# Roots of the last row tiles on ScalarE, the last tile in three column pieces, and output projections placed at other items

**Profiler page.** One profiled execution on the slowest core, in us unless ns is written; L12 is line 12 of the kernel. 1 busy time (PEld: TensorE's weight loads), 2 busy tenths in 40 slices (PEclk: granted clock), 3 DMA queues, 4 the chain that ended last, 5 costly groups with the idle time before them and its releaser, 6 DMA issues.

```text
span 1208.8 us, 18674 instructions; the slowest of 8 cores (1200.7 to 1208.8 us)
## 1 busy us (share of the span) xinstructions
PE 1177.4 (97%) x6822; PEld 618.6 (51%) x6822; DVE 552.1 (46%) x860; ACT 195.8 (16%) x354; POOL 152.7 (13%) x215
## 2 busy tenths in 40 slices
PE   7999999999999999999999999998999999999996
PEld 5444444466666544445655444443444466666442
DVE  1121227743222386447688755675135432222565
ACT  1111110011111000321522123122100011111000
POOL 1111111110000011001111021121101100000011
PEclk9999999999999999999999999999999999999998
DMA  9999975469444235795789978587933374441131
GB/s 156 138 152 164 171 118 132 114 143 155 71 81 77 60 110 150 123 235 107 154 185 201 159 154 158 103 201 167 192 79 105 88 158 70 73 79 24 70 113 64
DMA packets 83290, 152.83 MB, mean 126 GB/s; under 512 B 40032, under 2 KB 42720, under 8 KB 83184
## 3 DMA queue, kind: packets, MB, share of 16 engines
q0 software_dynamic: 26736, 73.97, 38.8%
q1 hardware_dynamic: 56464, 77.66, 23.8%
HBM read 189.45 MB, written 28.64 MB: 180 GB/s over the span
## 4 chain that ended last, share of the span: by engine, by line
PE 84%; DVE 6%; DMA 5%; issue 3%; ACT 1%; POOL 1%; DVEq 0%; SPq 0%; ACTq 0%; POOLq 0%
PE ps L571 53%; PE ps L555 28%; PE ps L802 2%; DMA sb_xT<-xpq 2%; DMA sb_RH<-uscr 1%; DVE sb_stt L486 1%; DMA sb_xT<-sb_xb 1%; DVE sb_xq L501 1%; DVE sb_xq L476 1%; DMA uscr<-sb_RH 1%; DVE sb_xq L508 1%; DVE sb_xq L480 1%; ACT sb_sg L590 0%; DVE sb_sttc L929 0%; DVE sb_RH L592 0%
## 5 line engine op out<-in xcount | busy, mean ns | idle before, releaser
L571 PE MATMUL ps<-sb_xT,sb_ring 128*128 128x347 bf16 (+3 forms) x4384 | 770.0, 337 | 13.3 <-DVE sb_RH L592 4.6
L571 PEld LDWEIGHTS ps<-sb_xT,sb_ring 128*128 128x128 bf16 x4384 | 427.0, 98 | 346.3 <-issue 27.7
L592 DVE TENSOR_TENSOR sb_RH<-sb_sg,ps 128x347 bf16<-128x347 f32 (+3 forms) x224 | 129.3, 578 | 454.1 <-ACT sb_sg L590 450.8
L555 PE MATMUL ps<-sb_RW,sb_RH 128*128 128x512 bf16 x1408 | 305.1, 379 | 0.6 <-DVE sb_xq L480 0.6
L555 PEld LDWEIGHTS ps<-sb_RW,sb_RH 128*128 128x128 bf16 x1408 | 137.5, 98 | 167.1 <-issue 1.9
L590 ACT ACTIVATE sb_sg<-ps 128x347 f32<-128x347 f32 (+3 forms) x224 | 113.6, 508 | 629.4 <-PE ps L571 620.3
L459 POOL TENSOR_TENSOR sb_mv<-sb_mv,sb_neghalf 128x1 f32<-128x1 f32 (+1 forms) x51 | 59.8, 1173 | 478.9 <-DVE sb_mv L457 478.9
L476 DVE SCALAR_TENSOR_TENSOR sb_xq<-sb_xq,ps 128x1024 f32<-128x1024 f32 (+2 forms) x52 | 62.2, 1197 | 91.4 <-PE ps L555 84.1
L399 POOL DMA_DIRECT2D sb_ring<-wgu x87 | 47.4, 545 | 414.4 <-PE ps L571 414.0
L508 DVE SCALAR_TENSOR_TENSOR sb_xq<-sb_xq,sb_mv,sb_lnb 128x1024 f32<-128x1024 f32 (+1 forms) x50 | 64.2, 1284 | 12.2 <-POOL sb_mv L459 7.7
L486 DVE BATCH_NORM_STATS2 sb_stt<-sb_xq 128x6 f32<-128x512 f32 (+1 forms) x102 | 65.5, 683 | 3.7
(11 more groups left out here) (64 smaller groups left out, 275.7 us busy)
## 6 DMA issues: line engine op xcount, KB each, us to landing
sb_ring<-wgu POOLq DMA_DIRECT2D x87, 512.0 KB, 6.8
xk<-sb_xq SPq DMA_DIRECT2D x32, 512.0 KB, 4.6
sb_xq<-xk SPq DMA_DIRECT2D x32, 512.0 KB, 6.2
sb_RW<-wd POOLq DMA_DIRECT2D x22, 512.0 KB, 10.7
sb_RH<-uscr SPq DMA_DIRECT2D x32, 263.0 KB, 8.0
sb_xq<-xp SPq DMA_DIRECT2D x16, 512.0 KB, 5.2
sb_ring<-win POOLq DMA_DIRECT2D x16, 512.0 KB, 5.9
yp<-sb_xq SPq DMA_DIRECT2D x15, 512.0 KB, 2.9
```

What stands on the lines that cost most here:

```text
L555: ins = e.matmul(ps[:n, bank(yb + h)], lhsT=lhs(f), rhs=rhs(f, h), start=(f == 0), stop=(f == nk - 1))
L571: ins = e.matmul(out, lhsT=ring[:, slot, cw:cw + 128], rhs=xT_rhs(b, k, tok0, n), start=(k == 0), stop=(k == KC - 1))
L592: P.op("dve", lambda e: e.tensor_tensor(out=hT[:, f, tok0:tok0 + n], in0=sg[:, p_ % 2, :n], in1=ps[:, bu * 512: bu * 512 + n], op=ALU.mult ...
```

**Old kernel.**

| what | value |
|---|---|
| time, median of 3 runs | 1206.21 us (1205.71 to 1211.1) |
| profiled execution, its own time | 1210.41 us |
| its span, slowest core (2) | 1208.8 us |
| spans of the eight cores | 1200.7 to 1208.8 us |
| mean granted TensorE clock by core | 0.994 to 0.997 |
| TensorE busy | 1177.4 us (97%) |
| VectorE busy | 552.1 us (46%) |
| ScalarE busy | 195.8 us (16%) |
| GpSimd busy | 152.7 us (13%) |

**Reference program.**

```python
def causal_depthwise(ctx, new, w): # depthwise causal convolution over time, width w.shape[0]
    ...

def swiglu(x, w_gate, w_up, w_down):
    return (jax.nn.silu(x @ w_gate) * (x @ w_up)) @ w_down

def token_mixers(h, ctx_a, ctx_b, w_in, b_in, w_dw_a, b_dw_a, ln_conv_g, ln_conv_b, w_dw_b, w_o, b_o):
    z = h @ w_in + b_in                                    # (B, T, D_IN)
    a_val, a_gate, g_b, g_c, b_val = jnp.split(...)
    u = a_val * jax.nn.sigmoid(a_gate)                     # group A: width-31 convolution
    ua, new_ctx_a = causal_depthwise(ctx_a, u, w_dw_a)
    ua = jax.nn.silu(layer_norm(ua + b_dw_a, ln_conv_g, ln_conv_b))
    v = g_c * b_val                                        # group B: width-3 convolution
    vb, new_ctx_b = causal_depthwise(ctx_b, v, w_dw_b)
    ub = g_b * vb
    out = jnp.concatenate([ua, ub], axis=-1) @ w_o + b_o   # shared output projection
    return out, new_ctx_a, new_ctx_b

def trunk_layer(x, ...):
    x = layer_norm(ALPHA * x + 0.5 * swiglu(x, f1_wg, f1_wu, f1_wd), ln_f1_g, ln_f1_b)
    m, new_a, new_b = token_mixers(x, ...)
    x = layer_norm(ALPHA * x + m, ln_mix_g, ln_mix_b)
    x = layer_norm(ALPHA * x + 0.5 * swiglu(x, f2_wg, f2_wu, f2_wd), ln_f2_g, ln_f2_b)
    return x, new_a, new_b
```

**Change tried.** The roots of the last four row tiles are computed on ScalarE (Sqrt with the bias 4 EPS) and inverted on VectorE behind the gain; an activation with Sqrt is issued once after the last hidden product. The last tile is computed in pieces of 512, 384 and 128 columns, with statistics of three pieces. The output projections of block 0 move from items 10, 12, 15, 17, 21, 23, 27, 29 to 8, 10, 12, 15, 18, 21, 24, 27; those of block 1 from 14 to 21 and 23 to 13, 14, 16, 17, 19, 20, 22, 23, 25, with the cast three items behind in place of two; the weight loads behind them move one or two items.

```diff
--- before.py
+++ after.py
@@ -256,6 +256,7 @@
         cs = sb("cs", [128, 3, DA], BF16)
         sg = sb("sg", [128, 2, 512], F32)
         stt = sb("stt", [128, 2, 2, 6], F32)
+        stt3 = sb("stt3", [128, 3, 6], F32)
         mv = sb("mv", [128, 2, 8], F32)
         sttc = sb("sttc", [128, 2, 6], F32)
         mvc = sb("mvc", [128, 2, 8], F32)
@@ -344,7 +345,8 @@
         P.op("act", lambda e: e.activation(out=dummy[0:2, 4:5], in_=dummy[0:2, 0:1], func=AF.Silu), reads=["dummy"],
              writes=["dummy2"])
         P.op("dve", lambda e: e.memset(halo[:], 0.0), writes=[("haloA", c) for c in range(4)] + [("haloB", c) for c in range(4)])
-        P.op("dve", lambda e: e.memset(neghalf[:], -0.5), writes=["neghalf"])
+        P.op("dve", lambda e: e.memset(neghalf[:, 0:1], -0.5), writes=["neghalf"])
+        P.op("dve", lambda e: e.memset(neghalf[:, 1:2], 4.0 * EPS), writes=["eps4"])
 
         state = {"up": 0, "xq": 0, "xb": 0, "ln": 0, "fetched": 0, "used": 0, "done": 0}
 
@@ -486,14 +488,23 @@
             P.op("dve", lambda e: e.bn_stats(out=stt[:n, sl, h, :], in_=xq[:n, s_, h * 512:(h + 1) * 512]),
                  reads=[("xq", s_)], writes=[("stt", sl, h)])
 
-        def ln_stats(c, eps, bn=True):
+        def ln_stats(c, eps, bn=True, on_act=False):
             s_, n, sl = c["s"], c["n"], c["sl"]
             if bn:
                 bn_half(c, 0)
                 bn_half(c, 1)
-            P.op("dve", lambda e: e.bn_aggr(out=mv[:n, sl, 0:2], in_=stt[:n, sl, :, :].rearrange("p a b -> p (a b)")),
+            P.op("dve", lambda e: e.bn_aggr(out=mv[:n, sl, 0:2], in_=stt[:n, sl, 0:2, :].rearrange("p a b -> p (a b)")),
                  reads=[("stt", sl, 0), ("stt", sl, 1)], writes=[("mv", sl)])
-            rstd_a(n, sl, eps, mv, "")
+            if on_act:
+                P.op("act", lambda e: e.activation(out=mv[:n, sl, 4:5], in_=mv[:n, sl, 1:2], func=AF.Sqrt, bias=neghalf[:n, 1:2]),
+                     reads=[("mv", sl), "eps4"], writes=[("mv1", sl)])
+            else:
+                rstd_a(n, sl, eps, mv, "")
+
+        def invert(c):
+            n, sl = c["n"], c["sl"]
+            P.op("dve", lambda e: e.reciprocal(out=mv[:n, sl, 2:3], in_=mv[:n, sl, 4:5]), reads=[("mv1", sl)],
+                 writes=[("mv2", sl)])
 
         def ln_gain(c, h0=0, h1=2, slot=0):
             s_, n, sl = c["s"], c["n"], c["sl"]
@@ -644,6 +655,9 @@
         def d_phase(b, which, pre, last):
             tl = d_order(b)
             got = dict(enumerate(pre))
+            if last and b == 1:
+                P.op("act", lambda e: e.activation(out=dummy[0:2, 4:5], in_=dummy[0:2, 0:1], func=AF.Sqrt),
+                     reads=["dummy"] + [("hT", NFC - 1, g0) for (g0, _) in groups_of(1)], writes=["dummy2"])
             for pos, (t, tok0, n) in enumerate(tl):
                 yb = 4 + 2 * (pos % 2)
                 end = last and b == 1 and pos == len(tl) - 1
@@ -652,13 +666,28 @@
                 lhs = lambda f, tok0=tok0, n=n: hT[:, f, tok0:tok0 + n]
                 rhs = lambda f, h: wd[:, f, h * 512:(h + 1) * 512]
                 if end:
-                    for h in range(2):
-                        P.op("pe", lambda e, h=h: row_matmuls(e, n, yb, NFC, lhs, rhs, (h,)), reads=rd, writes=pst(yb + h))
-                        ln_z(c, yb, 2.0 * ALPHA, h, h + 1)
-                        bn_half(c, h)
-                    ln_stats(c, 4.0 * EPS, False)
+                    c["sl"] = state["ln"] % 2
+                    sl, s_ = c["sl"], c["s"]
+                    for j, (a, m, bk) in enumerate(((0, 512, yb), (512, 384, yb + 1), (896, 128, 0))):
+                        def pe(e, a=a, m=m, bk=bk):
+                            ins = None
+                            for f in range(NFC):
+                                ins = e.matmul(ps[:, bk * 512:bk * 512 + m], lhsT=lhs(f), rhs=wd[:, f, a:a + m], start=(f == 0),
+                                               stop=(f == NFC - 1))
+                            return ins
+                        P.op("pe", pe, reads=rd, writes=pst(bk))
+                        P.op("dve", lambda e, a=a, m=m, bk=bk: e.scalar_tensor_tensor(
+                            out=xq[:, s_, a:a + m], in0=xq[:, s_, a:a + m], scalar=2.0 * ALPHA, in1=ps[:, bk * 512:bk * 512 + m],
+                            op0=ALU.mult, op1=ALU.add), reads=[("xq", s_)] + list(pst(bk)), writes=[("xq", s_)])
+                        P.op("dve", lambda e, a=a, m=m, j=j: e.bn_stats(out=stt3[:, j, :], in_=xq[:, s_, a:a + m]),
+                             reads=[("xq", s_)], writes=[("stt3", j)])
+                    P.op("dve", lambda e: e.bn_aggr(out=mv[:, sl, 0:2], in_=stt3[:].rearrange("p a b -> p (a b)")),
+                         reads=[("stt3", j) for j in range(3)], writes=[("mv", sl)])
+                    P.op("act", lambda e: e.activation(out=mv[:, sl, 4:5], in_=mv[:, sl, 1:2], func=AF.Sqrt, bias=neghalf[:, 1:2]),
+                         reads=[("mv", sl), "eps4"], writes=[("mv1", sl)])
                     dst = yp[b * BLK + tok0: b * BLK + tok0 + n, :]
                     ln_gain(c, 0, 1, 2)
+                    invert(c)
                     ln_gain(c, 1, 2, 2)
                     for h in range(2):
                         co = slice(h * 512, h * 512 + 512)
@@ -677,12 +706,16 @@
                     P.op("pe", lambda e, n=n, yb=yb, lhs=lhs, rhs=rhs: row_matmuls(e, n, yb, NFC, lhs, rhs), reads=rd,
                          writes=pst(yb, 2))
 
-                def one(c=c, yb=yb):
+                root = last and b == 1 and pos >= len(tl) - 4
+
+                def one(c=c, yb=yb, root=root):
                     ln_z(c, yb, 2.0 * ALPHA)
-                    ln_stats(c, 4.0 * EPS)
-
-                def two(c=c):
+                    ln_stats(c, 4.0 * EPS, on_act=root)
+
+                def two(c=c, root=root):
                     ln_gain(c, slot=2 if last else 0)
+                    if root:
+                        invert(c)
 
                 def three(c=c):
                     if last:
@@ -1181,7 +1214,7 @@
         main = a_items(1, [(c, g) for c in range(4) for g in range(3)])
         main += b_items(1, 12, sides)
         spread_s1(sides, range(11), st[1:])
-        spread_s3(sides, 0, [10, 12, 15, 17, 21, 23, 27, 29], (4,), (7,), 6, 3)
+        spread_s3(sides, 0, [8, 10, 12, 15, 18, 21, 24, 27], (4,), (7,), 6, 3)
         spread(sides, [6, 9], [lambda: rep_in(0), lambda: rep_in(1)])
         spread_conv(sides, [14, 15, 20, 21, 26, 27, 34, 35], (6,), 35)
         run(main, sides)
@@ -1189,10 +1222,10 @@
 
         sides = {}
         spread_s1(sides, range(2, 15), s1_steps(1))
-        spread_s3(sides, 1, list(range(14, 22)) + [23], (4,), (6, 7))
+        spread_s3(sides, 1, [13, 14, 16, 17, 19, 20, 22, 23, 25], (4,), (6, 7), 4, 3)
         spread(sides, [25], [out_steps])
         spread(sides, [14, 36], [lambda: load_ln(4, 2), lambda: load_ln(5, 1)])
-        spread(sides, [2, 4, 6, 8, 10, 26, 28, 30, 33, 36, 39],
+        spread(sides, [2, 4, 6, 8, 10, 28, 30, 32, 34, 37, 40],
                [(lambda i=i: load_wd(1, i)) for i in (0, 1, 2, 3, 9, 4, 5, 6, 7, 8, 10)])
         spread(sides, [41], [lambda: pre.update(x=d_loads(0, 1, 3))])
         state["other"] = True
```

**Outcome.** New time over old: 0.9927, so faster.

The changed kernel takes 1198.22 us (median of 5 runs, 1196.67 to 1201.22) against 1206.66 us (1205.71 to 1211.1) for the kernel before: the ratio is 0.9927, interval 0.9903 to 0.995. That is 8.4 us faster (by the interval 6.0 to 11.7 us), where 3.8 us were forecast. Executions in the slow state, 2.5% to 19% longer with a lower granted clock on one die, are left out of all times and ratios in this document.

What follows compares the result with a forecast made beforehand. The prediction took TensorE as the bound, so only its idle time could be won. Its terms 1.0 + 1.5 + 0.5 + 0.8 sum to 3.8 us (0.3%), giving 1202.4 us, range 1198.5 to 1207.

Steps and rivals of the forecast that it cites:

- The root leaves GpSimd, but it was hidden behind the gain already.: Program's end: moving the root off GpSimd was counted as nothing; the dropped addition (0.15 us) and the added reciprocal cancel.
- Counted 1.5 us of the waits for the gated product and 0.5 us of the waits for the projection's eviction.: Block 1: gaps between projection pairs and a later cast save 1.5 us behind the 16-row tile, 0.5 us of eviction waits.
- The wait for the transposed tile goes, counted 1 us.: Block 0's last projection moves from item 29 to 27, removing a 2.54 us wait; 1 us on the slowest cores' median.
- Counted 0.8 us for the last tile in three pieces.: Program's end: a 128-column last piece shortens the last half's eviction and statistics (0.69 us each); 0.8 us gained.
- The way to the other side: block 0's new places delay VectorE's queue, 5 us slower.: Block 0's projections from item 8, among layer-norm transposes: TensorE waits some 5 us more than saved, 1208 to 1212; slower 0.10.

**Why the prediction was wrong, and where it was right.**

The main cause of the 8.4 us is in two places. The end of the program no longer waits for GpSimd's closing DRAIN: 3.5 us on every core. This is shown by the kernel before with the roots alone moved to ScalarE (its end came 2.4 us instead of 5.9 behind VectorE's last instruction) and by the changed kernel with one power, which nobody reads, put back on GpSimd (5.4 us). And block 0's second feed-forward lost 5.0 us of waits on cores that waited for no transfer (193.1 to 188.1 us). This is shown by the kernel before with only block 1's projections moved and their casts one item later: 188.4 us on six of eight cores. With 0.75 us from the last tile that is 9.3 us for a typical core; the measured 8.4 us is the slowest core's, and its interval of 6.0 to 11.7 us holds both.

**"The root leaves GpSimd, but it was hidden behind the gain already."** The prediction gave this part of the change nothing, and this step failed. For VectorE's path it is right: with the roots alone on ScalarE, VectorE's last instruction ended 0.1 us sooner. But it followed the chain of waits only, and that ends with VectorE. Between VectorE's last instruction and the end of the span lay 5.9 us, while the last stores landed about 2 us after their issue; nothing in the prediction asked what filled the rest. It was GpSimd's DRAIN, 8.65 us from the issue of its last instruction, and the change moved that instruction from 8.9 to 40.7 us before the end. The Trainium skill, in "VectorE: DVE Perf Modes", section "The DRAIN you can't avoid", gives about 12 ns on all five engines for the DRAINs of the runtime's own preamble and postamble. Those that count here stand on the kernel's line 188, where its block ends, so the figure doesn't cover them, and the trace has 7 ns on SyncE, 1.4 us on VectorE and 8.3 to 9.2 us on GpSimd.

**Counted 1.5 us of the waits for the gated product and 0.5 us of the waits for the projection's eviction.** The mechanism was half of it and the size was off: the stage gained 5.0 us, not 2.0. The three waits for the gated product, 3.8 us in all, shrank to 0.33. The prediction took the later cast and the gaps between the projections as terms that add up. They don't: the later casts alone gained about 1 us of the stage, the projections' new places alone made it 8.7 us longer (201.8 us), both together gained 4.7 to 5. With the cast where it was, the gaps put a projection right where VectorE, held up by a Silu behind the cast, had not evicted the bank; with the cast moved and no gaps, one wait of 2.5 us stayed. The Trainium skill states in "PSUM — Partial Sum Buffer", section "Engine vs sequencer instructions", that ScalarE, VectorE and GpSimd take their queues strictly in order; the trace of the kernel with the new places alone agrees, with a Silu at 760.7 us behind a cast that had waited 5.38 us.

**The wait for the transposed tile goes, counted 1 us.** Right that it goes: it is gone on all eight cores (0.2 to 2.5 us on five before). Its worth is not in the typical core but in the late one. With block 1's places and casts but block 0's old places, one core waited 7.5 us, the slowest core lay 10.0 us behind the fastest over all runs (5.7 in the changed kernel), and no gain of the kernel as a whole could be told from none. With block 0's new places alone put into the kernel before, the runs drew together, to 1206.0 to 1209.7 us where they had reached 1216.8. How much of the 8.4 us comes from it can't be told, since the runs scatter by more than that. The prediction also left the clock out: on core 2 of the kernel before the idle time of 2.54 us was followed by 3.4 us at 1.2 GHz, and the 16 matmuls after it took 5.30 us where 3.62 is the rule.

**Counted 0.8 us for the last tile in three pieces.** Right: from its first weight load to VectorE's last instruction 14.48 us in place of 15.23, though the last weight load ends 0.37 us later with the 22 matmuls more. The roots alone account for 0.1 of these 0.75 us.

**The way to the other side: block 0's new places delay VectorE's queue, 5 us slower.** It did not happen to the change, but it is what block 1's places do without the later cast (8.7 us in the stage). The risk was real and looked for in the wrong block: block 0's new places cost a wait of 1.3 us for the third gate, 0.5 us net.

**What to carry to other kernels.**

Look behind the last instruction of the chain: list when each engine's closing DRAIN starts and ends, and if the span ends with GpSimd's, take GpSimd off the last microseconds. Here its last instruction had to end some 8 us before the end, an estimate from the 7.77 us of DRAIN behind it. By that, moving the last tile's root alone would have been enough (the power before it ended at 1192.9 us, and SyncE was ready only at 1205.0), but this was not tried. Where side work is placed among items, an in-order engine couples the placements: move the instruction that waits (the cast) and the one that needs the bank together, and don't judge either alone. A part that only protects against late transfers shows in the spread of the cores and of the runs, not in the median core; where the slowest core is the metric, it can decide whether a gain elsewhere reaches the time. That it did so here is likely and not shown, since the changed kernel and the one without this part did not run side by side.

**What the runs showed of the hardware.**

- GpSimd's closing DRAIN lasts 8.3 to 9.2 us from the issue of its last instruction and ends 7.75 to 7.77 us after that instruction's end, on 64 of 64 cores. VectorE's ends 0.05 us after its last instruction (1.4 us for two of 0.75), SyncE's takes 7 ns.
- After TensorE had idled 2.1 to 2.5 us, its clock fell to 1.2 GHz for 3.4 us in some cases and not in others: 2.54 us on core 2 of the kernel before did it, and 2.5 us on core 1 with block 1's casts alone, 2.40 us on core 0 with its places alone, and 2.69 us on core 1 of the kernel before, did not.
- Eight transposes of 128x1024 bf16 landed after 4.2 to 17.0 us on one core of one execution, median 5.6.
